# A 512-channel SSM kernel table, computed straight into its transposed layout instead of being turned afterwards

## What was changed

The products are made with the operands exchanged: `pw` of one group (64 partitions by 128 columns) is the stationary operand and 16 columns of C (`ct`) move. The block diagonal copies, the ScalarE copy and the four transposes go; VectorE adds the skip term from two PSUM banks, one for the even and one for the odd groups, a step earlier.

```diff
-        ct_re, = over(34 * LEN + 512, ("ct_re", [P, 16, 32]))
-        ct_bd = ct_re, kern.rearrange("p (j c) -> p j c", c=32)
...
-                b = open_("o_")
-                for r in range(4):
-                    for ri, pw in enumerate((pw_re, pw_im)):
-                        for x in range(4):
-                            j = 4 * r + x
-                            ins = mm(ops_[b][32 * x:32 * x + 32, r * P:(r + 1) * P], ct_bd[ri][:, j, :],
-                                     pw[:, j].rearrange("p a b -> p (a b)"), start=ri == 0, stop=ri == 1)
-                close(ins, b, "o_")
-
-            def turn_kernel():
-
-                b = (T.ring["o_"] - 1) % 2
-                pe.wait_ge(sems[f"o_stored{b}"], T.at(f"o_stored{b}"))
-                transposes("t_", [(lambda t, r=r: t[:, r * P:(r + 1) * P], pwt[:, 1, r * P:(r + 1) * P], 0)
-                                  for r in range(4)])
+                banks = open_("o_"), open_("o_")
+                for g in range(32):
+                    j, r0 = g // 2, 64 * (g % 2)
+                    out = ops_[banks[g % 2]][:, 16 * j:16 * j + 16]
+                    mm(out, pw_re[r0:r0 + 64, j].rearrange("p a b -> p (a b)"), ct[r0:r0 + 64, 0, j, :],
+                       start=True, stop=False)
+                    ins = mm(out, pw_im[r0:r0 + 64, j].rearrange("p a b -> p (a b)"), ct[r0:r0 + 64, 2, j, :],
+                             start=False, stop=True)
+                    if g >= 30:
+                        close(ins, banks[g % 2], "o_")
...
-              tables = {4: kernel_products, 5: lambda: (turn_kernel(), turn_powers(0)),
-                          6: lambda: turn_powers(1), 7: lambda: turn_powers(2)}
+              tables = {4: kernel_products, **{5 + n: lambda n=n: turn_powers(n) for n in range(3)}}
...
-                if m == 4:
-                    o = result(T, "o_")
-                    act.wait_ge(sems[f"o_full{o}"], T.at(f"o_full{o}"))
-                    fn(pwt[:, 1, :], ops_[o][:], ACT.Copy).then_inc(
-                        sems[f"o_stored{o}"], T.up(f"o_stored{o}"))
...
-                if m == 6:
-                    act.wait_ge(*kernel_table[0])
+                if m == 5:
+                    for _ in range(2):
+                        o = others(T, "o_")
+                        act.wait_ge(sems[f"o_stored{o}"], T.at(f"o_stored{o}"))
                     dma(kern_d[0:P], kern[:], "ssm_out")
                     dma(kern_d[P:2 * P], zero_s[:], "ssm_out")
...
-                for ri in range(2):
-                    step(v.memset(ct_bd[ri], 0.0))
-                    for r in range(2):
-                        rows = slice(64 * r, 64 * r + 64)
-                        step(v.tensor_copy(ct_bd[ri][rows, :, 16 * r:16 * r + 16], ct[rows, 2 * ri]))
...
-                yield
-                others(T, "o_")
-                o = result(T, "t_")
-                dve.wait_ge(sems[f"t_full{o}"], T.at(f"t_full{o}"))
-                v.tensor_tensor(kern[:], tps[o], skip, ALU.add).then_inc(
-                    sems[f"t_stored{o}"], T.up(f"t_stored{o}"))
-                for _ in range(4):
+                for f in range(2):
+                    o = result(T, "o_")
+                    dve.wait_ge(sems[f"o_full{o}"], T.at(f"o_full{o}"))
+                    v.tensor_tensor(kern[:].rearrange("p (j f c) -> p f j c", f=2, c=16)[:, f],
+                                    ops_[o][:, 0:256].rearrange("p (j c) -> p j c", c=16),
+                                    skip.rearrange("p (j f c) -> p f j c", f=2, c=16)[:, f], ALU.add).then_inc(
+                        sems[f"o_stored{o}"], T.up(f"o_stored{o}"))
+                for _ in range(5):
                     yield
```

More of the change, by code:

```diff
@@ L1986, in mlp @@
                         residual(by_name[f"down{i}{half}"], (8, 40)[i], i == 1, twice=i == 1)
-            kernel_table = []
             def tables(m):
-                if m == 4:
-                    o = result(T, "o_")
-                    act.wait_ge(sems[f"o_full{o}"], T.at(f"o_full{o}"))
-                    fn(pwt[:, 1, :], ops_[o][:], ACT.Copy).then_inc(
-                        sems[f"o_stored{o}"], T.up(f"o_stored{o}"))
-                if m == 5:
-                    o = others(T, "t_")
-                    kernel_table.append((sems[f"t_stored{o}"], T.at(f"t_stored{o}")))
                 if m >= 5:
```

## The program it belongs to

```python
bar_re, bar_im = mag * cos(li * dt), mag * sin(li * dt)        # one complex pole per group and state (32 x 64)
bb_re = z_re[..., None] * br_ - z_im[..., None] * bi_           # input weights, 32 x 64 x 16
bb_im = z_re[..., None] * bi_ + z_im[..., None] * br_
h = associative_scan(h[t] = bar * h[t-1] + bb @ u[t])
y = einsum('bsgp,gcp->bsgc', h_re, c_re) - einsum('bsgp,gcp->bsgc', h_im, c_im) + d_skip * u
```

## Where the time went without the edit

| | before |
|---|---|
| median of 3 runs (lowest to highest) | 2151.6 us (2151.37 to 2155.89) |
| the profiled execution: time, span | 2151.6 us, 2149.8 us |
| TensorE (PE) busy | 2126.3 us, 99% of the span |
| VectorE (DVE), ScalarE (ACT), GpSimd (POOL) busy | 1093.6 us, 816.6 us, 876.1 us |
| granted TensorE clock, mean | 0.998 |

### Profiler output for the unedited kernel

One profiled execution on the slowest core, in us unless ns is written; L12 is line 12 of the kernel. 1 busy time (PEld: TensorE's weight loads), 2 busy tenths in 40 slices (PEclk: granted clock), 3 DMA queues, 4 the chain that ended last, 5 costly groups with the idle time before them and its releaser, 6 DMA issues.

```text
span 2149.8 us, 33306 instructions
## 1 busy us (share of the span) xinstructions
PE 2126.3 (99%) x13167; PEld 1809.5 (84%) x13167; DVE 1093.6 (51%) x1682; ACT 816.6 (38%) x1359; POOL 876.1 (41%) x396
## 2 busy tenths in 40 slices
PE   8999999999999999999999999999999999999998
PEld 7987899999999777888888788888878788888886
DVE  5577655634633385420343479465664645443225
ACT  4358644223323493431333323344323423222234
POOL 2312644443444464444444433233434444444442
PEclk9999999999999999999999999999999999999999
DMA  6720145334433602333333365233222243333331
GB/s 170 169 58 2 36 131 154 91 97 123 128 91 107 173 3 80 97 98 89 97 94 92 113 146 155 78 87 85 84 83 88 78 118 98 90 95 91 89 105 59
DMA packets 375113, 210.73 MB, mean 98 GB/s; under 512 B 26463, under 2 KB 367552, under 8 KB 374096
## 3 DMA queue, kind: packets, MB, share of 16 engines
q1 hardware_dynamic: 364726, 192.60, 31.6%
q10 hardware_dynamic: 10266, 16.41, 2.8%
HBM read 196.96 MB, written 15.40 MB: 99 GB/s over the span
## 4 chain that ended last, share of the span: by engine, by line
issue 42%; PE 36%; POOL 19%; DVE 2%; ACT 1%; POOLq 0%; DVEq 0%; ACTq 0%
POOL w_lo L902 19%; PE acc L1040 8%; PE acc L1041 8%; PE acc L1042 8%; PE acc L1128 3%; PE ops L1190 2%; PE tps L1156 1%; PE ops L1184 1%; PE tps L1150 1%; PE acc L968 1%; PE tps L1100 0%; PE acc L970 0%; PE acc L969 0%; DVE a_n L2616 0%; POOLq L901 0%
## 5 line engine op out<-in xcount | busy, mean ns | idle before, releaser
L902 POOL TENSOR_TENSOR w_lo<-raw,w_hi 128x1024 fp32r<-128x1024 f32 x326 | 792.1, 2430 | 1155.0 <-ACT w_hi L1652 1145.2
L1652 ACT ACTIVATE w_hi<-raw 128x1024 fp32r<-128x1024 f32 x325 | 344.4, 1060 | 1013.5 <-PE acc L1042 991.0
L1040 PE MATMUL acc<-hr_hi,w_hi 128*128 128x512 f32 x1056 | 421.7, 399 | 0.6 <-DVE qkv L3082 0.6
L1042 PE MATMUL acc<-hr_hi,w_lo 128*128 128x512 f32 x1056 | 417.7, 396 | 0.0
L1041 PE MATMUL acc<-hr_lo,w_hi 128*128 128x512 f32 x1056 | 417.6, 395 | 0.0
L1040 PE MATMUL acc<-hn_hi,w_hi 128*128 128x264 f32 (+1 forms) x872 | 256.8, 294 | 3.0 <-DVE hn_lo L2548 1.7
L1041 PE MATMUL acc<-hn_lo,w_hi 128*128 128x264 f32 (+1 forms) x872 | 253.4, 291 | 0.0
L1042 PE MATMUL acc<-hn_hi,w_lo 128*128 128x264 f32 (+1 forms) x872 | 253.2, 290 | 0.0
L1040 PEld LDWEIGHTS acc<-hr_hi,w_hi 128*128 128x128 f32 x1056 | 198.5, 188 | 49.7 <-issue 1.8
L1042 PEld LDWEIGHTS acc<-hr_hi,w_lo 128*128 128x128 f32 x1056 | 198.4, 188 | 47.9
L1041 PEld LDWEIGHTS acc<-hr_lo,w_hi 128*128 128x128 f32 x1056 | 198.5, 188 | 47.2 <-issue 0.7
(11 more groups left out here) (477 smaller groups left out, 3717.2 us busy)
## 6 DMA issues: line engine op xcount, KB each, us to landing
raw<-in_w_up SPq DMA_DIRECT2D x64, 512.0 KB, 4.0
raw<-in_w_down SPq DMA_DIRECT2D x64, 512.0 KB, 4.0
raw<-in_w_in SPq DMA_DIRECT2D x56, 512.0 KB, 3.8
raw<-in_w_ffn_gate SPq DMA_DIRECT2D x22, 512.0 KB, 3.7
raw<-in_w_ffn_up SPq DMA_DIRECT2D x22, 512.0 KB, 3.8
raw<-in_w_in_even SPq DMA_DIRECT2D x18, 512.0 KB, 8.6
raw<-in_w_ffn_down SPq DMA_DIRECT2D x16, 512.0 KB, 4.0
raw<-in_w_in_odd SPq DMA_DIRECT2D x10, 512.0 KB, 5.6
```

The lines of the kernel that those rows point to most:

```text
L902: nc.gpsimd.tensor_tensor(w_lo[:, part], raw[:, slot], w_hi[:, part].bitcast(F32), ALU.subtract).then_inc(sems["lo"], T.up("lo"))
L1040: mm(out, w_hi[:, part, w0 + k, :], xh, start=s0, stop=False)
L1042: ins = mm(out, w_lo[:, part, w0 + k, :], xh, start=False, stop=s1)
L1652: fn(w_hi[:, n % 2], raw[:, n % 4], ACT.Copy).then_inc(sems["hi"], T.up("hi"))
```

## Measured

The kernel now needs 0.51% more time.

| | before | after |
|---|---|---|
| median (lowest to highest) | 2153.6 us (2151.4 to 2155.9) | 2167.9 us (2162.3 to 2172.2) |
| ratio, 95% interval | | 1.0051 [1.0036, 1.0065] |
| the profiled execution: time, span | 2151.6 us, 2149.8 us | 2161.1 us, 2159.2 us |
| granted TensorE clock, mean, profiled execution | 0.998 | 0.997 |
| the same, over the executions listed after the change | | 0.994 to 0.997 |

The change made the kernel slower by about half a per cent. The time goes with the clock: over the 22 executions listed after the change, the six with a mean clock of 0.997 took 2159.6 to 2161.2 us, the three with 0.994 took 2170.3 to 2172.2 us.

What follows compares the result with a forecast made beforehand. TensorE was taken to bound the stretch: 4.8 us of new products less 2.9 us removed gives +1.9 us, or 2153.5 us, range 2150.0 to 2157.0, within 0.2% with chance 0.84.

Steps and rivals of the forecast that it cites:

- TensorE bounds the stretch: Where the change acts, ScalarE's rounding of the next weights waits for TensorE's last product of a tile, 56.8 us in 100.
- What is removed: Taken from TensorE: products with C 1.88 us, four transposes 0.43 us, wait of the powers' second transposes 0.59 us; together 2.90 us.
- The cost put down for the new products: On TensorE, 64 products bounded by 3.0 and 6.6 us; the middle, 4.8 us, was taken as the estimate.
- Both prices used, 46 and 103 ns: Time per load on TensorE: 46 ns from 16 transpose loads in alternating halves, 103 ns from 160 loads with wider moving operands.
- the loads set the pace: In the new products each load of 64 partitions by 128 columns, 186 ns, outweighs moving only 16 columns.
- loads for the two halves of the partitions overlap: Even and odd groups lie in different partition halves, so neighbouring 186 ns loads can overlap, at 46 to 103 ns each.
- The rival priced for a slower end: Real and imaginary loads share a half and bank, may not overlap: 11.9 us, net +9.0, 2160.6 us; slower end given 0.12.
- VectorE's additions hold nobody up: VectorE's two additions from PSUM replace one and wait for nothing that TensorE waits for in turn; no cost put down.

## Looking back

### Why the prediction missed

The prediction said +1.9 us on the 2151.6 us of three executions of before, 2153.5 us, within 0.2%; measured were 2165.3 and 2167.9 us in two sessions, against 2153.6 us before in each, so 11.7 and 14.3 us more. Two causes are shown. The exchanged products are more TensorE work than was counted, a net 4.2 us. And while they run, with only 16 columns moved by each, TensorE's granted clock falls from 2.4 to 1.2 GHz, for 6.7 us in one trace and 13.5 us in another, which costs 3.3 and 6.75 us directly. With each product moving 64 columns instead of 16, and nothing else altered, the clock stays high in the trace and the changed kernel takes 2158.2 us, 3.8 us above before, so the larger part of the loss goes with the narrow movement. A further few microseconds are lost later, at 1250 to 1290 us, and how they come about is not settled.

- That TensorE bounds the stretch, so that its time there moves the end, was right: after the change ScalarE's rounding of the weights waits 61.5 us in 100 for TensorE's last product of a tile.
- What is removed was right: 1.88 us of products, 0.43 us of transposes, and a wait of 0.59 us, which is gone from the trace after.
- The cost put down for the new products, "again 64 products" at 4.8 us, was the step that failed first. The 64 of the kernel before were counted in the trace, where each of these fp32 calls appears twice: they are 32 calls. The 64 of the changed kernel were counted in its code, so they are 128 instructions in the trace. Both prices used, 46 and 103 ns, were prices of one instruction of the trace, and the lower one came from transposes, whose loads of that form last 138 ns on average and not 188. The measured 56 ns lies between them, and 128 x 56 ns = 7.1 us, where 4.8 us were put down. The sum at a high clock is then 7.1 - 2.9 = +4.2 us; with 64 columns moved, and the clock high in the trace, +3.8 us was measured.
- That the loads set the pace, and that loads for the two halves of the partitions overlap, fits all that was measured: a load lasts 188 ns and they start 56 ns apart, with 16 columns moved and with 64, so the pace is not that of the movement. Nor is it a fixed price of an instruction, as the 64 instructions of the kernel before, with loads of 32 columns, took 1.88 us, 29 ns each. In the code a real and an imaginary product alternate, two instructions each, while the timeline has four of the one line and then four of the other; the likeliest reading is that an even and an odd group run side by side, each with an instruction every 112 ns. The Trainium skill, "TensorE: Matmul & The Clock Gate", section "LDWEIGHTS (loading the stationary operand)", says that a load's time goes by its columns and not by its partitions. The trace agrees: these loads of 64 partitions and the main projection's loads of 128 partitions both last 188 ns.
- The rival priced for a slower end, loads of one group that do not overlap, 64 at 186 ns each, did not happen. That its 2160.6 us lies nearer to the measured times is luck: it too counts 64 loads where there are 128.
- The clock was a term that the prediction did not have, the second step that failed. In the kernel before, the granted clock at this place was 1.00. In every trace with 16 columns moved (two of the changed kernel, one of its products split in two stretches, one of the kernel before with the products merely added) it fell to 0.50 during the products or, behind the second of the split stretches, about 1 us after them, and came back a few microseconds later in the work that follows. In both traces with 64 columns it did not fall. The profile shows PE without an idle gap from 450 us up to the fall, so the busy share, 99% of the span, gave no warning. The Trainium skill, "TensorE: Matmul & The Clock Gate", section "What's actually happening", describes a gate that passes half of the clock's pulses unless activity releases it, and names two states, half and full. The trace agrees with the levels, 0.50 and 1.00. The Trainium skill, same page, section "HAM oscillation — how this bites in real kernels", puts the fall down to idle gaps of the engine; here the measurement differs, as in each of the four traces with 16 columns the clock first fell with no idle gap between 450 us and the fall.
- That VectorE's additions hold nobody up was right: VectorE waits 4.9 us for the products, and TensorE does not wait for the additions. That nothing else of the change costs time fits too: the kernel before with only the narrow products added, and the rest of the change left out, took 2167.8 us, 13.4 us more than before; with the same products 64 columns wide it took 2160.3 us, 6.7 us more. The changed kernel with 64 columns cost 3.8 us, and 6.7 - 3.8 = 2.9 us is what was put down for the work removed, though either cost is uncertain by about 2.6 us.

What stays open is the later part. VectorE's wait for the transfer of the rotated keys lasted 4.4 us in the kernel before. In the four traces with 16 columns moved it lasted 6.7 and 7.7 us (the changed kernel), 8.0 us (split) and 9.0 us (products added to the kernel before), with TensorE idle behind it for 1.5 to 5.3 us; in the two with 64 columns it lasted 5.8 and 4.0 us, with TensorE idle for 0.6 us at most at a time. In three of the four, all but the first trace of the changed kernel, the clock then fell once more at 1270 to 1285 us, in or shortly after this idle time of TensorE, 2.5 to 5.3 us; by the granted clock this costs at most 1.7 us in the second trace of the changed kernel and 3.4 us in each of the other two. A shift in time alone does not do it, since the 64-column products added to the kernel before put off the first rotation of the keys by 9.1 us and left the wait at 4.0 us, while the changed kernel put it off by 8.3 us and waited 6.7 us. So the longer wait goes with the fall of the clock in these traces, but by what path, or whether partly by chance in single executions, no run separates. Narrow products also need not be the only occasion of a lower clock: two of 17 executions of the kernel before, and two of ten of the changed kernel with 64 columns, had a mean clock of 0.997 and took 2.8 to 7.5 us longer than the median of their kind; none of them was traced.

### What to carry to other kernels

Compare counts and prices in the same unit, both from the trace, before multiplying: here one product in fp32 is two instructions in the trace, while a transpose, or a wide product in the type float32r, is one. When operands are exchanged so that a load of 128 columns serves a movement of 16, price the loads first and then look at the granted clock during and behind them, since an engine that reads as 100% busy ran here at half speed. Where the load sets the pace anyway, moving neighbouring columns along, to be overwritten by their own products, can be free: 64 columns took 7.2 us, against the 7.1 us worked out for 16 at the high clock, and the clock stayed high. Even so the exchange did not pay: 7.1 us of products replaced 2.9 us of work.

### What was not expected of the hardware

The granted clock fell to 0.50 in products of 16 columns without an idle gap, at different points of the same stretch: after 5.4 us of them in one execution and after 2.6 us in another. The slow time, 6.7 and 13.5 us, then reached into the wide products behind. With four times the columns moved for each load the pace stayed at 56 ns, 7.2 us for the 128 instructions, and the clock at 1.00.
